# Routing to experts on one core: split-half gather and scatter, slot gates on the eviction, no barriers

**Profiler page.** How to read it: one execution, slowest core, us unless ns; L and a number is a source line. 1 busy time by engine, 2 the same in 40 slices (tenths; PEclk the granted TensorE clock), 3 DMA queues, 4 the chain that set the end, 5 groups by cost and what they waited for, 6 DMA issues and landing times.

```text
span 3354.8 us, 50828 instructions
## 1 busy us (share of the span) xinstructions
PE 3174.3 (95%) x20540; PEld 2841.6 (85%) x20540; DVE 2297.3 (68%) x2552; ACT 1620.7 (48%) x1613; POOL 111.4 (3%) x118
## 2 busy tenths in 40 slices
PE   7999999999998799999999999899579999998999
PEld 7989899999897688788788888799448998996799
DVE  7975288757742589888788988489894444548344
ACT  3446144345541477677677777343104423435333
POOL 0003000000310000000000000000000000000000
PEclk8999999989998899999999999999789999998999
DMA  8630387634202299999999999445105553540253
GB/s 356 247 139 1 141 318 303 228 127 174 89 26 101 108 366 365 339 368 368 330 362 369 372 364 365 150 178 186 51 1 201 185 192 126 190 172 28 89 187 125
DMA packets 130040, 703.18 MB, mean 210 GB/s; under 512 B 11184, under 2 KB 15552, under 8 KB 74048
## 3 DMA queue, kind: packets, MB, share of 16 engines
q1 hardware_dynamic: 118816, 650.30, 52.9%
q0 software_dynamic: 6880, 48.24, 3.6%
q10 hardware_dynamic: 4160, 2.12, 0.2%
HBM read 698.50 MB, written 1.07 MB: 209 GB/s over the span
## 4 chain that ended last, share of the span: by engine, by line
PE 58%; DVE 5%; ACT 2%; issue 1%; DMA 0%; PEld 0%; ACTq 0%; SPq 0%; DVEq 0%; PEldq 0%
PE banks L489 17%; PE banks L490 16%; PE banks L491 16%; PE banks L433 3%; DVE big L1223 2%; PE banks L982 1%; PE banks L446 1%; PE banks L791 1%; PE banks L1052 1%; DVE tail L1223 0%; DVE tail L1242 0%; PE banks L1084 0%; DMA ring<-in_wall 0%; DVE big L1948 0%; DVE ring_low L1223 0%
## 5 line engine op out<-in xcount | busy, mean ns | idle before, releaser
L1223 DVE TENSOR_TENSOR ring_low<-ring,parts 128x2048 fp32r<-128x2048 f32 x570 | 1297.3, 2287 | 383.2 <-ACT parts L2157 350.1
L489 PE MATMUL banks<-parts 128*128 128x256 f32 (+1 forms) x3712 | 1170.3, 315 | 37.5 <-DVE tail_parts L1223 17.9
L490 PE MATMUL banks<-tail_parts,parts 128*128 128x256 f32 x3744 | 1061.5, 284 | 0.0
L2157 ACT ACTIVATE parts<-ring 128x2048 fp32r<-128x2048 f32 x234 | 448.5, 1916 | 807.9 <-PE banks L491 708.1
L491 PE MATMUL banks<-parts,ring_low 128*128 128x256 f32 x2816 | 797.2, 283 | 0.0
L489 PEld LDWEIGHTS banks<-parts 128*128 128x128 f32 x3712 | 707.4, 191 | 79.7 <-issue 39.4
L2230 ACT ACTIVATE parts<-ring 128x2048 fp32r<-128x2048 f32 x336 | 644.5, 1919 | 218.0 <-DMA ring<-in_wall 208.8
L490 PEld LDWEIGHTS banks<-tail_parts,parts 128*128 128x128 f32 x3744 | 711.8, 190 | 1.9 <-issue 1.9
L491 PEld LDWEIGHTS banks<-parts,ring_low 128*128 128x128 f32 x2816 | 537.1, 191 | 0.0
L490 PE MATMUL banks<-ring_low,parts 128*128 128x512 f32 x896 | 354.9, 396 | 0.0
L491 PE MATMUL banks<-parts,tail_parts 128*128 128x512 f32 x896 | 352.7, 394 | 0.0
(11 more groups left out here) (416 smaller groups left out, 3468.4 us busy)
## 6 DMA issues: line engine op xcount, KB each, us to landing
ring<-in_wall SPq DMA_DIRECT2D x616, 1024.0 KB, 6.1
big<-in_wall POOLq DMA_DIRECT2D x40, 1024.0 KB, 5.4
big<-in_w_k POOLq DMA_DIRECT2D x1, 2048.0 KB, 9.8
big<-in_w_v POOLq DMA_DIRECT2D x1, 2048.0 KB, 16.5
big<-bias_table ACTq DMA_DIRECT2D x2, 1024.0 KB, 7.2
constants<-in_con SPq DMA_DIRECT2D x1, 1249.5 KB, 9.1
x<-in_x SPq DMA_DIRECT2D x1, 1024.0 KB, 6.8
big<-big POOLq DMA_DIRECT2D x16, 64.0 KB, 5.2
```

What stands on the lines that cost most here:

```text
L489: pe.matmul(o, high, in_high, start=start, stop=False, **kw)
L490: pe.matmul(o, high, in_low, start=False, stop=False, **kw)
L1223: return ve.tensor_tensor(out, a, b, op)
L2157: act(parts(w_high(room, n), UNIT), ring[n % RING][:, :], ACT.Copy).then_inc(sem("w_high"), 1)
```

**Old kernel.**

| what | value |
|---|---|
| median of 3 runs | 3359.55 us (3358.26 to 3359.64) |
| the profiled execution's own time | 3356.61 us |
| its span in the trace | 3354.8 us |
| TensorE matmuls busy | 3174.3 us, 95% |
| weight loads of TensorE busy | 2841.6 us, 85% |
| VectorE busy | 2297.3 us, 68% |
| ScalarE busy | 1620.7 us, 48% |
| HBM read | 698.50 MB |

**Reference program.**

```python
logits = (hf @ router_w).astype(jnp.float32) + router_b.astype(jnp.float32)
top_logit, top_idx = lax.top_k(logits, TOP_K)
top_w = jax.nn.softmax(top_logit, axis=-1)
...
def expert_block(args):
    toks, e = args
    xb = h_pad[toks]
    return (jax.nn.silu(xb @ w1[e]) * (xb @ w3[e])) @ w2[e]
...
y = y.reshape(n_rows, D) * row_w[:, None].astype(h.dtype)
out = jax.ops.segment_sum(y, row_tok, num_segments=T + 1)[:T]
```

**Modification.** The logits are computed tile by tile as normalised tiles arrive, ahead of the transposes. The transposed hidden states are split into high and low halves; the one-hot matrices need no split. The gather takes four experts' matrices as one moving operand of 512 columns, twice. The branch is taken once the fullest expert's count is known, with the gather inside it. The gate matrices are built and transposed beside the first weight units. Each expert's output is multiplied by its slots' gates as it leaves PSUM, into a high half by ScalarE and a low half by VectorE, and the scatter is two fp32r products per expert with the 0/1 matrix. The barriers go, and the sum starts from PSUM alone. Removed runs are cut short in the diff.

```diff
...
+    def gather(batch):
+        pe.wait_ge(sem("sel"), batch + 1)
+        for part, source in enumerate((HN_HIGH, HN_LOW)):
+            for k in range(KT):
+                if part == 0 and batch:
+                    pe.wait_ge(sem("gathered"), k + 1)
+                elif part == 0 and k in (0, 4):
+                    pe.wait_ge(sem("hn_high" if k == 0 else "hn_low"), 4)
+                for n in range(NT):
+                    mm = pe.matmul(bank[k][:, :], parts(source + n * 1024 + k * P, P),
+                                   parts(SEL + n * 1024 + batch * 512, 512), start=(part == 0 and n == 0),
+                                   stop=(part == 1 and n == NT - 1))
+                if part:
+                    mm.then_inc(sem("gather_ps"), 1)
+    def scatter():
+        for t in range(KT):
+            for e in range(EXPERTS):
+                if t == 0:
+                    pe.wait_ge(sem("expert_out"), e + 3)
+                for part, at_e in enumerate((y_high(e), 8192 + e * 1024)):
+                    mm = pe.matmul(half((0, 1, 4, 5)[t // 2], t % 2), parts(at_e + t * P, P), parts(SELT + e * TOK, TOK),
+                                   start=(e == 0 and part == 0), stop=(e == EXPERTS - 1 and part == 1))
+            if t % 2:
+                mm.then_inc(sem("scatter"), 1)
     def experts_slots():
+        for batch in range(2):
+            gather(batch)
         pe.wait_ge(sem("xh_low"), 1)
+        pe.wait_ge(sem("gathered"), KT + 2)
         slots_up(0, 0, 0, 0, *XHL[0])
         slots_up(0, 1, 1, 0, *XHL[0])
+        pe.wait_ge(sem("sel"), 3)
+        pe.wait_ge(sem("gathered"), 2 * KT)
+        for c in range(16):
+            mm = pe.transpose(bank[2 + c // 4][:, (c % 4) * P:(c % 4 + 1) * P], big(SELG + c * P, P), ident)
+        mm.then_inc(sem("selt_ps"), 1)
+        pe.wait_ge(sem("selt_out"), 1)
         with pe.Fori(0, EXPERTS // 2 - 1) as i:
             slots_expert(i, 0)
             slots_expert(i, 1)
         slots_expert(0, EXPERTS - 2)
         slots_expert(0, EXPERTS - 1)
+        scatter()
...
-        pe.wait_ge(*at("normed", 8, 3))
+        for k in range(KT):
+            pe.wait_ge(*at("normed", k + 1, 3))
+            for n in range(NT):
+                mm = pe.matmul(bank[0][:, n * 8:n * 8 + 8], H[:, k * TOK + n * P:k * TOK + (n + 1) * P],
+                               par("router_w", 8, k * 8), start=(k == 0 and n == 0), stop=(k == KT - 1),
+                               skip_group_check=True)
+        mm.then_inc(sem("logits"), 1)
+        pe.matmul(bank[2][:, 0:128], ones, upper, start=True, stop=True).then_inc(sem("slot_row"), 1)
         for n in range(NT):
             for k in range(KT):
                 mm = pe.transpose(bank[4 + 2 * n + k // 4][:, (k % 4) * P:(k % 4 + 1) * P],
                                   H[:, k * TOK + n * P:k * TOK + (n + 1) * P], ident)
-        mm.then_inc(sem("hn_ps"), 1)
-        for n in range(NT):
-            for k in range(KT):
-                mm = pe.matmul(bank[0][:, n * 8:n * 8 + 8], H[:, k * TOK + n * P:k * TOK + (n + 1) * P],
-                               par("router_w", 8, k * 8), start=(k == 0), stop=(k == KT - 1))
-        mm.then_inc(sem("logits"), 1)
-        pe.wait_ge(sem("hn_out"), 1)
+                if k % 4 == 3:
+                    mm.then_inc(sem("hn_ps"), 1)
         pe.wait_ge(sem("masks"), 1)
-        pe.matmul(bank[5][:, 0:8], upper, SM[:, MASK:MASK + 8], start=True, stop=True)
-        pe.matmul(bank[5][:, 8:16], ones, SM[:, MASK:MASK + 8], start=True, stop=False)
...
-        stage_end(pe, "pe")
+        pe.matmul(bank[1][:, 0:16], upper, SM[:, MASK:MASK + 16], start=True, stop=False, skip_group_check=True)
+        pe.matmul(bank[1][:, 8:24], ones, view(SM, MASK, [[16, 2], [1, 8]]), start=False, stop=True, skip_group_check=True)\
+            .then_inc(sem("places"), 1)
+        pe.wait_ge(sem("count"), 1)
         most = pe.value_load(SMU[0:1, 24:25], min_val=0, max_val=TOK)
         with pe.If(most <= P):
             experts_slots()
         with pe.Else():
             experts_dense()
-        stage_end(pe, "pe")
-        for t in range(KT):
-            for e in range(EXPERTS):
-                mm = pe.matmul(half(t // 2, t % 2), GATHERED[:, e * 1024 + t * P:e * 1024 + (t + 1) * P], big(SELT + e * TOK, TOK),
-                               start=(e == 0), stop=(e == EXPERTS - 1))
-            if t % 2:
-                mm.then_inc(sem("scatter"), 1)
...
             if b == 4 and e + 1 < EXPERTS:
                 slots_in_low(i, e + 1)
+            if b == 6:
+                if e == 0:
+                    ve.wait_ge(sem("selt_out"), 1)
+                gates_turned = BIG[:, bass.ds(i * 512 + (SELT + e * TOK), TOK)]
+                ve.tensor_reduce(SM[:, SLOT_GATE + e % 2:SLOT_GATE + e % 2 + 1], gates_turned, AX, ALU.add)\
+                    .then_inc(sem("slot_gate"), 1)
+                ve.wait_ge(sem("slot_gate"), i * 2 + (e + 1))
+                ve.tensor_scalar(PARTS[:, bass.ds(i * 512 + (SELT + e * TOK), TOK)], gates_turned, 0.0, None, ALU.is_gt)
             ve.wait_ge(sem("x_turned_high"), i * 28 + (block + 1))
             tt(turned(FGB, b), bank[6 + b % 2][:, 0:TOK], turned(FSB, b).bitcast(F32), ALU.subtract)\
                 .then_inc(sem("x_turned_low"), 1)
                     slots_low(i, q + 3)
                 slots_gate(i, q + 1, block + 1)
-        last = 4 + 3 * (BLK1 * e + BLK1 - 1) - (0 if e + 1 < EXPERTS else 2)
-        ve.wait_ge(sem("unit_done"), i * 84 + (MOE + last + 1))
         for c in range(2):
-            ins = ve.tensor_scalar(GATHERED[:, bass.ds(i * 2048 + (e * 1024 + c * 512), 512)],
-                                   bank[4 - e % 2 * 2 + c][:, :], 1.0, None, ALU.mult)
+            ve.wait_ge(sem("y_high"), i * 4 + (2 * e + c + 1))
+            if e < EXPERTS - 2:
+                high = PARTS[:, bass.ds(i * 2048 + (e * 1024 + c * 512), 512)]
+            else:
+                high = parts(y_high(e) + c * 512, 512)
+            ins = ve.scalar_tensor_tensor(PARTS[:, bass.ds(i * 2048 + (8192 + e * 1024 + c * 512), 512)],
+                                          bank[4 - e % 2 * 2 + c][:, :], SM[:, SLOT_GATE + e % 2:SLOT_GATE + e % 2 + 1],
+                                          high.bitcast(F32), ALU.mult, ALU.subtract)
         ins.then_inc(sem("expert_out"), 1)
     def experts_slots_v():
+        slots_low(0, 0)
+        for e in range(EXPERTS):
+            for n in range(NT):
+                c = 8 * n + e
+                ins = ve.tensor_scalar(big(SELG + (2 * e + n) * P, P), big(SLOTS, P), SM[:, PLACE + c:PLACE + c + 1],
+                                       SM[:, GATE + c:GATE + c + 1], ALU.is_equal, ALU.mult)
+        ins.then_inc(sem("sel"), 1)
         slots_in_low(0, 0)
-        for q in range(4):
+        for q in range(1, 4):
             slots_low(0, q)
+        ve.nop().then_inc(sem("expert_out"), 2)
         slots_gate(0, 1, 0)
         with ve.Fori(0, EXPERTS // 2 - 1) as i:
             slots_expert_v(i, 0)
             slots_expert_v(i, 1)
         slots_expert_v(0, EXPERTS - 2)
         slots_expert_v(0, EXPERTS - 1)
+        for b in range(4):
+            ve.wait_ge(sem("scatter"), b + 1)
+            for t in (2 * b, 2 * b + 1):
+                ins = ve.scalar_tensor_tensor(X[:, t * TOK:(t + 1) * TOK],
+                                              bank[(0, 1, 4, 5)[b]][:, (t % 2) * TOK:(t % 2 + 1) * TOK],
+                                              MOD[:, 48 + 40 + t:48 + 41 + t], X[:, t * TOK:(t + 1) * TOK], ALU.mult, ALU.add)
+            ins.then_inc(sem("x_new"), 1)
...
         ve.wait_ge(sem("logits"), 1)
         lk(tt(SM[:, 0:16], bank[0][:, 0:16], par("router_b", 16), ALU.add))
         for n in range(NT):
-            lk(ve.max(SM[:, 16 + 8 * n:24 + 8 * n], SM[:, 8 * n:8 * n + 8]))
-            lk(ve.max_index(SMU[:, 8 * n:8 * n + 8], SM[:, 16 + 8 * n:24 + 8 * n], SM[:, 8 * n:8 * n + 8]))
+            ins = ve.max(SM[:, 16 + 8 * n:24 + 8 * n], SM[:, 8 * n:8 * n + 8])
+        lk(ins)
+        tt(view(SM, 48, [[1, 2]]), view(SM, 17, [[8, 2]]), view(SM, 16, [[8, 2]]), ALU.subtract).then_inc(sem("route_arg"), 1)
+        for n in range(NT):
+            ins = ve.max_index(SMU[:, 8 * n:8 * n + 8], SM[:, 16 + 8 * n:24 + 8 * n], SM[:, 8 * n:8 * n + 8])
+        lk(ins)
         lk(ve.tensor_copy(SM[:, 32:48], SMU[:, 0:16]))
-        tt(view(SM, 48, [[1, 2]]), view(SM, 17, [[8, 2]]), view(SM, 16, [[8, 2]]), ALU.subtract).then_inc(sem("route_arg"), 1)
+        for first, o in enumerate((FIRST_IS, SECOND_IS)):
+            for n in range(NT):
+                ins = ve.tensor_scalar(SM[:, o + 8 * n:o + 8 * n + 8], con("iota", 8),
+                                       SM[:, 32 + first + 8 * n:33 + first + 8 * n], None, ALU.is_equal)
+        lk(ins)
+        lk(tt(SM[:, MASK:MASK + 16], SM[:, FIRST_IS:FIRST_IS + 16], SM[:, SECOND_IS:SECOND_IS + 16], ALU.add))
```

(168 more changed lines are left out.)

3 lines of the change are left out of this document (removed).

**After the run.** Change in run time: -1.7%.

The changed kernel took 3301.47 us (median of 4 runs, 3294.39 to 3305.91) against 3359.6 us (median of 4 runs of the kernel before): a ratio of 0.9825, 95% interval 0.9812 to 0.9837, so 58.1 us less. The profiled execution took 3305.91 us, the longest of the four.

The account below looks back on a forecast made before the run. TensorE is 95% busy, but between router and first expert product mostly waits or works in plain f32. 44 (front) + 14 + 2 (scatter) - 2.4 (expert ends) = 58 us; 3359.5 - 58 = 3301.5, predicted 3301, range 3288 to 3320.

Parts of the forecast that it names:

- Earlier first expert product: Front, router to experts: first expert product at about 1093 instead of 1142.41, some 49 us earlier.
- two reasons given for its 17 us: Gather: about 17 us because part runs at the low clock and the second half follows ScalarE's copies.
- Gate transposes behind it, 5 us back: Behind the first expert product: moved gate transposes and ScalarE's copy give back about 5 us, leaving 44 saved.
- Ends of the experts, 0.3 us each: Expert ends: ScalarE copy then VectorE subtraction replace a 1.29 us eviction, nearly all hidden; 2.4 us lost over eight.
- feared stall of 8 us per expert: Expert ends: added waits delay VectorE's low weight halves, TensorE stalls; 64 us lost, about 3366 us; slower given 0.02.
- Scatter, 14 us from the products and 2 from the lost barrier and addition: Scatter: 128 split products take about 15.5 us against 29.58 in f32, 14 saved; lost barrier and addition save 2.
- outside the routing nothing moves: All code outside the routing: claimed unchanged, with no term in the sum.

**Why the prediction was right.**

The forecast was 3301 us, 58 us less, from four terms: 49 us for an earlier first expert product, less 5 for gate transposes moved behind it, less 2.4 at the ends of the experts, plus 16 for the scatter. The kernel took 3301.47 us, 58.1 less. The mechanism held in each term, but for one reason given for the gather's time (below). The exact hit is luck: the stretch from the last residual update ahead of the routing (VectorE adding a stage's output to the hidden states) to the last one behind the scatter gained 64.65 us in the trace, 7 more than the sum, and the code behind it, at which the forecast put nothing, lost some 6 (below).

**The main cause.** The time came out of the serial routing work ahead of the experts and of the f32 products at both ends of them; the experts' own products didn't change. The first expert product came 53.15 us earlier, counted from the last residual update ahead of the routing (86.12 us, now 32.97). From the first scatter product to the last update behind it the time fell by 13.93 us (31.22, now 17.29). Between the two it rose by 2.43 us: 4.72 more up to the first expert's eviction, where the gate transposes now stand, 1.10 more from there to the last eviction, and 3.39 less from the last eviction to the scatter, which no longer waits at a barrier.

**What each part is worth.** The changed kernel with one part undone, by the growth of that stretch in one execution each (good to some 2 us) and by the growth of the median:

| undone in the changed kernel | stretch | median |
|---|---|---|
| no barriers; first weight conversions and gate matrices beside the gather | 21.10 us | 18.90 us |
| scatter of split halves (plain f32 put back) | 11.14 us | 3.56 us |
| gather of split halves (plain f32 put back) | 10.49 us | 6.88 us |
| dense path's gate rows taken off the way to the branch | 7.83 us | 8.54 us |
| logits ahead of the transposes | 4.01 us | 1.60 us |
| sum | 54.57 us of 64.65 | 39.48 us of 58.13 |

The medians give less. Each holds the spread of the code behind the scatter, and the four runs of the changed kernel alone lie 11.5 us apart; for the scatter and the logits the medians alone would prove little. What shows the scatter's part is its own time, 27.79 us against 16.38. The remaining 10 us of the stretch weren't undone by a run of their own. Some 3 of them may belong to the logits (estimate: put back, they ran at the higher clock and took 3.72 us, against 6.83 before). The shorter chain of small VectorE operations and the gate matrices moved behind the branch are in the rest; how much each holds was not tried, and the parts may also overlap.

**Earlier first expert product: right, 4 us too small.** The forecast had it at about 1093; it came at 1089.70. The logits were put at 6.83 us, the duration of before, and took 4.90 (granted clock 0.74, not 0.50), so VectorE had them at 1066.36 and not at 1067.6. The count for the branch was ready at 1071.3 and not at 1073. The gather was put at 17 us and took 16.41. Of the two reasons given for its 17 us, the low clock was there, 0.79 over the first half and 1.00 over the second; ScalarE's copies, which were expected to hold up the second half, are nowhere noted as a wait of TensorE. The forecast counted the gather before as 256 instructions; they are the rows of 128 f32 products, two for each, which changes nothing in the sum.

**Gate transposes behind it, 5 us back: right.** They take 1.91 us and TensorE then waits 2.44 us for ScalarE's copy: from 1095.20 to the next product at 1099.56 are 4.4 us.

**Ends of the experts, 0.3 us each: right in size.** From the eviction of the first expert to that of the last took 852.60 us before (1270.90 to 2123.50) and 853.70 us after (1222.91 to 2076.61): 1.1 us over seven experts, 0.16 each. In the four other kernels that evict in the same way it was 852.87 to 855.83 us, so 0 to 0.5 us each is all that can be said. At the end of the first expert VectorE does wait 1.42 us for ScalarE's copy, but TensorE has its next weights by then. The feared stall of 8 us per expert did not come: ScalarE's next weight copy had waited 1.69 us for a transfer at that place before, and the two gated copies, 1.25 us, went into that wait.

**Scatter, 14 us from the products and 2 from the lost barrier and addition: right, the second too small.** The forecast priced one split product of 256 columns at 0.12 us from the dense stage; 114 of them took 13.93 us, 0.122 each, and the whole scatter 16.38 us instead of 29.58, 13.2 less. With the scatter alone put back to plain f32, 64 products (128 rows in the trace, two for each) took 27.79 us, 0.434 each, 3.6 times one split product; two split products replace one. So 11.4 of the 13.2 us are the split; the other 1.8 go with the granted clock, 0.94 behind the barrier before and 1.00 without it. The Trainium skill, page "FP8 and Floating Point Precision", section "TensorE Precision Notes", says that true FP32 makes four passes through the array. The trace roughly agrees, with 3.6. The barrier and the addition saved 4.1 us and not 2: the scatter starts 3.39 us sooner behind the last eviction, and the last update ends 0.73 us sooner behind the scatter.

**What failed: "outside the routing nothing moves".** The untouched code behind the scatter took 1208.03 us in the profiled execution of the changed kernel and 1194.53 before, 13.50 more. In the five kernels with one part undone, with the same code there, it took 1197.12 to 1201.95 us. The excess has two parts. The larger, 7.24 us, is no cost of the change. In the attention stage the granted clock was 0.89 in the changed kernel's execution, for 143.18 us, and with the scatter alone put back 0.94 for 135.91 us:

```profile
2943.77:3079.68 135.91, 122.39 (x694) 87.90 (x693) 80.27 (x172) 57.65 (x185) 0.00 (x0) 0.94 0.11 39
```

The kernel before took 135.94 us there, and all five kernels with one part undone ran it at 0.94 in 135.91 to 137.32 us. The Trainium skill, page "TensorE: Matmul & The Clock Gate", section "What's actually happening", says that the number of slow products differs from run to run of one kernel. The four runs of the changed kernel agree in the main: 3305.91, 3304.55, 3298.38 and 3294.39 us went with mean granted clocks of 0.966, 0.965, 0.968 and 0.970.

The other part, 5.76 us, lies ahead of the attention stage and looks like a cost of the change: up to there the code behind the scatter took 839.26 us before, 845.02 in the changed kernel, 844.61 to 845.58 in the four kernels that keep the split scatter, and 841.85 with the scatter back in plain f32. About 2 us of it sit in the norm behind the scatter: TensorE starts its sum 1.28 us after the last split product and at once after the last f32 product.

```profile
2094.01 3.72 PE L441 MATMUL banks<-tail,constants 128*128 128x256 f32 x16 [1.28 <-issue]
```

In the 20 us from the start of the next norm's sum the granted clock was 0.69 in the changed kernel, 0.68 to 0.71 in the other five and 0.81 before. With 5.76 us taken off, the 64.65 us of the stretch leave 58.9, near the 58.1 of the medians. There is one trace of the kernel before, so this part is likely and not proven.

**What to carry to other kernels.**

Price a serial stage by the engine that ends last at each handover, not by busy shares: here work for a path not taken, put back into VectorE's chain to the count, cost 7.8 us by itself. A barrier costs more than its own wait, namely the work that may no longer run ahead; with three barriers put back, 10.7 of the 21 us were TensorE waiting for conversions and gate matrices that had run beside the gather. A product at f32 accuracy with a 0/1 matrix on one side needs a split of the other side only: two fp32r products were enough here, and gather and scatter took 16.41 and 16.38 us where plain f32, put back into the same kernel one at a time, took 29.43 and 27.79.

**What the runs showed of the hardware that was not expected.**

Widening the moving operand from 128 to 512 columns did little for plain f32: 256 rows of 128 columns took 28.75 us at a granted clock of 1.00, 64 rows of 512 columns 29.43 us at 0.94, which is some 27.7 us at one clock (estimate). And the 32 rows of the logits (16 small products) took 6.83 us in the kernel before, 4.90 in the changed one and 3.72 in the changed one with the logits put back behind the transposes, 0.21, 0.15 and 0.12 us each, with the same operands. Their stretches in that order (the third figure from the end is the granted clock):

```profile
1067.23:1074.06 6.83, 6.83 (x33) 6.74 (x32) 0.00 (x0) 2.07 (x4) 0.00 (x0) 0.50 0.00 0
```

```profile
1061.42:1066.32 4.90, 4.90 (x33) 4.90 (x34) 2.17 (x6) 2.74 (x7) 0.00 (x0) 0.74 0.02 3
```

```profile
1069.17:1072.89 3.72, 3.72 (x34) 3.72 (x34) 0.00 (x0) 0.00 (x0) 0.00 (x0) 0.96 0.00 0
```

In the kernel before the clock was at the lower level of 1.2 GHz (0.50) all through, after TensorE had stood idle for 4.94 us and done the transposes. But in the third case the same came ahead, 4.93 us of idle time and the transposes, and the clock was at the higher level almost all through. So the idle time ahead does not settle by itself which clock such a short stage meets.
